# A two-layer decoder trunk: natural projection columns in groups of 512, 512 and 340, each in two half-contraction slots, with small moves in the router, the expert loop and the lowering

## The edit

The six slots of natural columns hold three groups of 512, 512 and 340 columns (the 84 and 256 of two former slots), each group as the upper and the lower half of the contraction, with a bank for each token tile. The halves of the third group are loaded by two transfers each. TensorE may begin on the second slot of layer 0 by pieces too. The router's product has the tokens on the partitions of its result, so that the transposes of it are gone. In the expert loop the gathered tokens are handed on by halves, TensorE reads the next expert's token count at the end of the one before, and VectorE lowers entry 3 of the next expert ahead of adding the results. The last output slot is lowered by VectorE, a high part of the output has another buffer, and three rounds of choosing keys move one slot later.

```diff
@@ -106,9 +106,12 @@
 
 
     NS, NP, LEAD, SLOTW = 6, 3, 4, KD * 256
-    W_IN_SLOTS = [(0, 256), (256, 256), (512, 256), (768, C_U - 768), (C_U, 256), (C_QC, 256),
-                  (C_KC, 256), (C_VC, 256)] + [(C_G + 256 * j, 256) for j in range(3 * D // 256)]
-    NIN = len(W_IN_SLOTS)
+    NATURAL = {1: [(0, 512)], 3: [(512, 512)], 7: [(1024, C_QC - 1024), (C_VC, 256)]}
+    IN_HALF = {0: (1, 0), 1: (1, 1), 2: (3, 0), 3: (3, 1), 6: (7, 0), 7: (7, 1)}
+    TURNED = {4: C_QC, 5: C_KC}
+    TURNED.update({8 + j: C_G + 256 * j for j in range(3 * D // 256)})
+    NIN = len(IN_HALF) + len(TURNED)
+    assert C_QC - 1024 + 256 <= 512 and NIN == 20
     NADA = 6 * D // 256
     KH = KD // 2
     F_CHUNKS = [(512 * j, min(512, FE - 512 * j)) for j in range((FE + 511) // 512)]
...
-        return ("vector" if key[0] in ("gate", "up", "down") else "gpsimd",)
+        return ("vector" if key[0] in ("gate", "up", "down") or key[0] == "out" and key[2] == 3 else "gpsimd",)
+    PIECEWISE = [("in", 0, 0), ("in", 0, 1)]
...
+            if j in NATURAL:
+                for t in range(TT):
+                    job({1: 0, 3: 2, 7: 6}[j] + t, "in", l, j, t)
+            if j in TURNED:
+                job(j % 2, "in", l, j)
...
+                else:
+                    eng.wait_ge(half_used, len(NATURAL) * l + list(NATURAL).index(IN_HALF[j][0]) + 1)
...
                 i = PLACE[key[0], key[2], key[3]] % NS
                 return (SPLIT0 + i) % NP if i < NP else i
-            return SPLITS.index(key) % NP
+            return NP if key[0] == "out" and key[2] == 1 else SPLITS.index(key) % NP
...
                 c = slice(i * n // pieces, (i + 1) * n // pieces)
                 last = eng.tensor_tensor(low_of(key)[:, c], ring[:, slot(key), c], high_of(key)[:, c].bitcast(F32), ALU.subtract)
-                if key == ("in", 0, 0) and i < pieces - 1:
+                if key in PIECEWISE and i < pieces - 1:
                     last.then_inc(first_low, 1)
             last.then_inc(low[w], 1)
...
+                elif kind == "in" and j in TURNED:
+                    d = columns(s, w_in[l], TURNED[j], 256)
                 elif kind == "in":
-                    d = columns(s, w_in[l], *W_IN_SLOTS[j])
+                    group, h = IN_HALF[j]
+                    total, at = sum(w for _, w in NATURAL[group]), 0
+                    for c0, w in NATURAL[group]:
+                        if at > 0:
+                            d.then_inc(loaded[s], 16)
+                        d = sp.dma_start(place(s, total, KH)[:, :, at:at + w],
+                                         w_in[l][KH * P * h:KH * P * (h + 1), c0:c0 + w].rearrange("(k p) n -> p k n", p=P))
+                        at += w
...
@@ -1117,7 +1141,8 @@
                         for i, part in enumerate((xnh, xnl)):
                             last = mm(ps[:, b0 + k // 4, (k % 4) * P:(k % 4 + 1) * P], part[:, t, k * P:(k + 1) * P], sel[:, t, :],
                                       t == 0 and i == 0, t == 1 and i == 1)
-                last.then_inc(gathered, 1)
+                    if k % 4 == 3:
+                        last.then_inc(gathered, 1)
...
+                        if (kind, ch) == ("gate", 0):
+                            pe.wait_ge(xg_ready, 2 * e + h + 1)
                         wait_split(pe, (kind, "moe", ch, h), e)
...
                 last_down()
...
-                for j, (c0, w) in enumerate(W_IN_SLOTS):
-                    if (l, j) != (0, 0):
+                for j in range(NIN):
+                    if ("in", l, j) not in PIECEWISE:
                         wait_split(pe, ("in", l, j))
-                    wait_free(pe, "in", l, j)
-                    wt, b = pair_tile(("in", l, j), w), bank("in", l, j)
-                    for m in range(2):
-                        for k in range(KD):
-                            if j == 0 and m == 0:
-                                wait_h(l, 0, k)
-                                if l == 0 and k < KD - 2 and k % 2 == 0:
-                                    pe.wait_ge(first_low, k // 2 + 1)
-                                if l == 0 and k == KD - 2:
-                                    wait_split(pe, ("in", 0, 0))
-                            if j <= 4 or j == 7:
-                                last = mm3(b[:, m * 256:m * 256 + w], tokens(k, slice(m * P, (m + 1) * P)), [x[:, k, :] for x in wt], k == 0, k == KD - 1)
-                            else:
+                    if j in TURNED:
+                        wait_free(pe, "in", l, j)
+                        wt, b = pair_tile(("in", l, j), 256), bank("in", l, j)
+                        for m in range(2):
+                            for k in range(KD):
                                 last = mm3(b[:, m * T:(m + 1) * T], [x[:, k, m * P:(m + 1) * P] for x in wt], tokens(k, slice(0, T)), k == 0, k == KD - 1)
-                    last.then_inc(full_of("in", l, j), 1)
+                        last.then_inc(full_of("in", l, j), 1)
+                    else:
+                        group, h = IN_HALF[j]
+                        w = sum(n for _, n in NATURAL[group])
+                        wt = pair_tile(("in", l, j), w, KH)
+                        for t in range(TT):
+                            if h == 0:
+                                wait_free(pe, "in", l, group, t)
+                            for kk in range(KH):
+                                k = KH * h + kk
+                                if j < 2 and t == 0:
+                                    wait_h(l, 0, k)
+                                if ("in", l, j) in PIECEWISE and t == 0:
+                                    if kk < KH - 1:
+                                        pe.wait_ge(first_low, (KH - 1) * j + kk + 1)
+                                    else:
+                                        wait_split(pe, ("in", l, j))
+                                last = mm3(bank("in", l, group, t)[:, 0:w], tokens(k, slice(t * P, (t + 1) * P)), [x[:, kk, :] for x in wt], k == 0, k == KD - 1)
+                            if h == 1:
+                                last.then_inc(full_of("in", l, group, t), 1)
+                        if h == 0:
+                            last.then_inc(half_used, 1)
...
-                        last = mm(bank("route", l)[0:E, 0:T], wroute[:, k, :], hraw[:, k // 2, (k % 2) * T:(k % 2 + 1) * T], k == 0, k == KD - 1)
+                        for t in range(TT):
+                            at = (k % 2) * T + t * P
+                            last = mm(bank("route", l)[:, t * E:(t + 1) * E], hraw[:, k // 2, at:at + P], wroute[:, k, :],
+                                      k == 0 and t == 0, k == KD - 1 and t == TT - 1, skip_group_check=True)
                     last.then_inc(full_of("route", l), 1)
-                    wait_read(pe, "route", l)
-                    wait_free(pe, "route_turned", l)
-                    for t in range(TT):
-                        last = pe.transpose(bank("route_turned", l)[:, t * E:(t + 1) * E], lgT[:, t * P:(t + 1) * P], ident[0:E, 0:E])
-                    last.then_inc(full_of("route_turned", l), 1)
...
+                    tokens_here = pe.alloc_register("tokens_here")
+                    pe.reg_load(tokens_here, tokens_of[0:1, 0:1])
                     with nc.Fori(0, E, engines=[pe.engine], hint_back_edge=True) as e:
-                        pe.wait_ge(xg_ready, e + 1)
                         for t in range(TT):
                             last = pe.transpose(ps[:, 3, t * P:(t + 1) * P], sel[:, t, :].bitcast(F32), ident)
                         last.then_inc(sel_turned, 1)
-                        pe.br_cond(has_few(pe, e), on_true="pe_few_tokens", on_false="pe_many_tokens")
+                        pe.br_cond(pe.snap(tokens_here) <= P, on_true="pe_few_tokens", on_false="pe_many_tokens")
                         with nc.body("pe_few_tokens", valid_engines=[pe.engine]):
                             few_tokens(e)
                             pe.br("pe_expert_end")
                         with nc.body("pe_many_tokens", valid_engines=[pe.engine]):
+                            pe.wait_ge(xg_ready, 2 * e + 2)
                             unit("moe", e)
+                            pe.reg_load(tokens_here, tokens_of[0:1, bass.ds(e + 1, 1)])
...
-                        c0, w = W_IN_SLOTS[j]
-                        copy_out(key, natP[:, :, c0:c0 + w], pairs(b, w))
+                    if j in NATURAL:
+                        for t in range(TT):
+                            wait_full(act, "in", l, j, t)
+                            b = bank("in", l, j, t)
+                            c0, w = NATURAL[j][0]
+                            last = act.activation(natP[:, t, c0:c0 + w], b[:, 0:w], ACT.Copy)
+                            if j == 7:
+                                last = act.activation(vc[:, t, :], b[:, w:w + 256], ACT.Copy)
+                            last.then_inc(free_of("in", l, j, t), 1)
...
```

(71 more changed lines are left out.)

15 lines of the change are left out of this document (5 added, 10 removed).

## What the kernel has to compute

```python
def reference(x, c, positions, w_ada, ...):        # x 1x256x1024 f32, 2 layers
    cond = silu(c)
    for layer in range(2):
        sh1, sc1, gt1, sh2, sc2, gt2 = split(cond @ w_ada[layer] + b_ada[layer], 6)
        h = rmsnorm(x, gain0) * (1 + sc1) + sh1
        # q_a 384, lat 128, k_rope 16, q_idx 256, k_idx 64, w_idx 4, u_pool 256,
        # q_c 256, k_c 256, v_c 256, gates 3072
        proj = h @ w_in[layer]
        y_a = indexed_top_k_attention(...)         # top 64 keys of each query
        y_b = multiscale_pool(u_pool)
        y_c = stick_breaking_attention(q_c, k_c, v_c)
        g_a, g_b, g_c = split(sigmoid(gates), 3)
        y = (g_a * (y_a @ w_br_a) + g_b * (y_b @ w_br_b) + g_c * (y_c @ w_br_c)) @ w_out[layer]
        x = x + gt1 * rmsnorm(y, gain1)
        h = rmsnorm(x, gain2) * (1 + sc2) + sh2
        if layer == 0:
            y = (silu(h @ w_gate) * (h @ w_up)) @ w_down       # inner width 2816
        else:                                                  # 8 experts, top 2, width 1408
            y = moe_swiglu(h, w_router, w_gate_e, w_up_e, w_down_e)
        x = x + gt2 * rmsnorm(y, gain3)
    return x
```

## Where the time went without the edit

| what | value |
|---|---|
| measured, median of 3 | 1211.08 us (1209.78 to 1211.12) |
| the profiled execution, its own time | 1209.36 us |
| its span, mean granted clock | 1207.4 us, 0.953 |
| TensorE busy | 1106.8 us (92%) |
| VectorE, ScalarE, GpSimd busy | 813.1, 664.8, 342.3 us |
| TensorE in 90 to 120 us, clock 1.00 | 30.00 us busy, 261 matmuls, mostly of 256 columns |
| layer 1 projection in 490 to 545 us | TensorE busy in all of it |
| router product in layer 1, from 683.15 us | 5.67 us; its turned result is copied at 689.79 us |
| first gather, from 694.52 us; the expert loop's first matmuls | at 706.55 us |
| DMA in 840 to 1207 us | 0.82 busy, 286 GB/s |

### Its profile

One profiled execution on the slowest core, in us unless ns is written; L12 is line 12 of the kernel. 1 busy time (PEld: TensorE's weight loads), 2 busy tenths in 40 slices (PEclk: granted clock), 3 DMA queues, 4 the chain that ended last, 5 costly groups with the idle time before them and its releaser, 6 DMA issues.

```text
span 1207.4 us, 18116 instructions
## 1 busy us (share of the span) xinstructions
PE 1106.8 (92%) x7016; PEld 987.1 (82%) x7017; DVE 813.1 (67%) x847; ACT 664.8 (55%) x702; POOL 342.3 (28%) x293
## 2 busy tenths in 40 slices
PE   2699899889999998999998689799899999999996
PEld 2699889879988996998997468699787878787885
DVE  6585767768766876427227567544678797979796
ACT  2335565454332335356664557443568786868774
POOL 1678468841000003875768200000000000000000
PEclk8689899999998998899999879899999999999998
DMA  9987566349887886554344338555589898989882
GB/s 337 317 297 235 195 216 224 136 181 334 297 299 245 323 296 187 175 175 132 114 156 144 102 126 287 204 178 184 175 313 331 296 347 280 347 302 325 324 315 87
DMA packets 142460, 287.85 MB, mean 238 GB/s; under 512 B 10020, under 2 KB 69564, under 8 KB 142140
## 3 DMA queue, kind: packets, MB, share of 16 engines
q1 hardware_dynamic: 132476, 260.43, 62.8%
q0 software_dynamic: 6832, 26.22, 5.9%
q10 hardware_dynamic: 3088, 0.28, 0.2%
HBM read 285.86 MB, written 1.05 MB: 238 GB/s over the span
## 4 chain that ended last, share of the span: by engine, by line
PE 75%; DVE 11%; issue 4%; ACT 4%; DMA 3%; POOL 2%; DVEq 1%; SPq 0%; ACTq 0%; POOLq 0%
PE ps L840 73%; DVE acc L1704 3%; ACT wh L1390 2%; POOL wl L629 1%; DVE wl L629 1%; DMA ring<-in_w_up_moe 1%; DVE big L1996 1%; DMA ring<-in_w_down_dense 1%; DVE big L1864 1%; ACT xn L1577 1%; PE ps L1140 1%; DVE x L1880 1%; DMA bias<-in_b_ada 0%; PE ps L898 0%; DVE xn L1804 0%
## 5 line engine op out<-in xcount | busy, mean ns | idle before, releaser
L1390 ACT ACTIVATE wh<-ring 128x2048 fp32r<-128x2048 f32 (+3 forms) x146 | 264.9, 1825 | 166.5 <-DMA ring<-in_w_up_dense 34.1
L629 POOL TENSOR_TENSOR wl<-ring,wh 128x512 fp32r<-128x512 f32 (+2 forms) x224 | 300.2, 1375 | 142.4 <-ACT wh L1390 134.9
L840 PE MATMUL ps<-hTh,wl 128*128 128x256 f32 x976 | 274.8, 282 | 0.0
L629 DVE TENSOR_TENSOR wl<-ring,wh 128x2048 fp32r<-128x2048 f32 (+1 forms) x90 | 193.9, 2177 | 63.4 <-ACT wh L1390 63.2
L840 PE MATMUL ps<-hTh,wh 128*128 128x256 f32 x760 | 217.7, 286 | 3.6 <-DVE hTl L1684 2.1
L629 DVE TENSOR_TENSOR wl<-ring,whx 128x2048 fp32r<-128x2048 f32 (+2 forms) x90 | 182.0, 2047 | 52.4 <-ACT whx L1390 52.4
L840 PE MATMUL ps<-hTl,wh 128*128 128x256 f32 x760 | 214.8, 283 | 0.0
L1390 ACT ACTIVATE whx<-ring 128x2048 fp32r<-128x2048 f32 (+2 forms) x90 | 154.1, 1721 | 69.3 <-DMA ring<-in_w_down_dense 31.2
L840 PEld LDWEIGHTS ps<-hTh,wl 128*128 128x128 f32 x976 | 187.3, 192 | 0.0
L800 POOL TENSOR_SCALAR var<-ss 128x1 f32<-128x1 f32 (+1 forms) x17 | 4.5, 267 | 548.8 <-ACT xn L1357 548.7
L840 PEld LDWEIGHTS ps<-hTh,wh 128*128 128x128 f32 x760 | 146.8, 193 | 7.2 <-issue 6.9
(11 more groups left out here) (259 smaller groups left out, 2108.6 us busy)
## 6 DMA issues: line engine op xcount, KB each, us to landing
ring<-in_w_down_moe SPq DMA_DIRECT2D x40, 1024.0 KB, 5.0
ring<-in_w_in SPq DMA_DIRECT2D x38, 1024.0 KB, 5.2
ring<-in_w_gate_moe SPq DMA_DIRECT2D x32, 1024.0 KB, 7.1
ring<-in_w_up_moe SPq DMA_DIRECT2D x32, 1024.0 KB, 5.2
ring<-in_w_ada SPq DMA_DIRECT2D x24, 1024.0 KB, 7.4
ring<-in_w_ada POOLq DMA_DIRECT2D x24, 1024.0 KB, 7.6
ring<-in_w_gate_moe SPq DMA_DIRECT2D x16, 768.0 KB, 4.5
ring<-in_w_up_moe SPq DMA_DIRECT2D x16, 768.0 KB, 4.5
```

What stands on the lines that cost most here:

```text
L629: last = eng.tensor_tensor(low_of(key)[:, c], ring[:, slot(key), c], high_of(key)[:, c].bitcast(F32), ALU.subtract)
L840: return pe.matmul(o, a, b, start=start, stop=stop, **kw)
L1390: act.activation(high_of(key), ring[:, slot(key), 0:width(key)], ACT.Copy).then_inc(high, 1)
```

## Expected

TensorE was taken to set the pace where the projection is widened. Savings of 4 us (layer 0), 3 (layer 1), 4 (router and first gather) and 4 (experts) sum to 15 us, for 1196 us; range 1188 to 1205 us.

## On the chip

Change in run time: -1.5%.

| | median | range | runs |
|---|---|---|---|
| before | 1210.52 us | 1209.78 to 1211.12 | 4 |
| after | 1191.76 us | 1188.94 to 1194.40 | 4 |

The ratio is 0.9845, with a 95% interval of 0.9816 to 0.9873: 18.8 us faster. The profiled execution of after took 1188.94 us, and that of before 1209.36 us; the spans of their two traces, 1186.6 and 1207.4 us, differ by 20.8 us.

A forecast was written before the change was run, and what follows sets the result against it.

The forecast's parts named there:

- The step that 512 columns cost what two times 256 did, and that only the 84-column slot was bad value: Widened projection: folding the 84-column slot's 48 matmuls, 5.3 us a layer, into 340-column products saves about 3 us a layer.
- The step that layer 0 gives a part back, counted as 4 us left of 5.5: Layer 0's projection: wider groups and the start by pieces keep 4 us, as projection transfers and GpSimd's pieces are close behind.
- The steps that the router saves 2 us and the first gather by halves 2 us more: Router without transposes and their copy, product 5.67 to about 4 us: 2 us; first gathered tokens handed on by halves: 2 us.
- The step that an expert saves at most 0.9 us, seven times, of which 4 us are taken: Expert loop: 0.56 us gap and 0.33 us low-part wait attacked; 4 us taken, since transfers at 286 GB/s wait close behind.
- The steps that the output slot lowered by VectorE and the moved rounds of choosing come to nothing: Output slot's low part on VectorE and later rounds of choosing keys: both taken as nothing in the sum.
- The way to slower that the prediction held strongest: Both layers: VectorE's 2.2 us lowering before each residual, later choosing and half slots' transfers delay TensorE; 1214 us, slower chance 0.05.

## Afterwards

### Why the prediction was right, and which of its terms were not

The time and the direction were right: 1196 us was forecast, 1188 to 1205, and 1191.76 us was measured, 18.8 us (1.55%) below before, where the forecast had 15. The sum was not right in its terms. That it came near is in part luck: misses in both directions cancelled.

**The main cause.** No one part makes the 18.8 us; several do, and one takes some back. Between the two traces, the expert loop gives 5.0 us, the handing over of the first gathered tokens by halves 3.3, layer 1's projection with the wide groups 6.3 (of which 2.1 are a dip of the clock in the trace of before), and layer 0's stretch from the mixers' transposes to the second norm 4.4, while the same stretch of layer 1 takes 4.3 back. Measured alone against the kernel before, the router and expert edits gave 1198.69 us against 1211.55 (ratio 0.9889, 0.9842 to 0.9935), the wide natural groups with the start by pieces 1201.36 us against 1210.47 (0.9928, 0.9888 to 0.9968), and the moved rounds of choosing with the moved conditioning sum 1203.69 us against 1210.47 (0.9937, 0.9911 to 0.9963). With the last output slot's low part returned to GpSimd the changed kernel took 1185.65 us, 6 us less than as it is. So each of the three gains by itself. Their medians put the router and expert edits first and the wide groups, which gave the change its name, second, but the intervals overlap, so the order is not shown; and the three gains add up to 28.8 us, more than the whole with the slot on GpSimd gained.

**The step that 512 columns cost what two times 256 did, and that only the 84-column slot was bad value: right.** Starts lie 0.23 us apart at 512 columns, 0.115 to 0.117 at 256 and 0.11 at 84. With slot 3 loaded and multiplied at 256 columns instead of 84, layer 1's projection took 52.2 us, against 52.0 in another trace of the narrow products. Forecast were 3 us a layer; layer 1 gained 2.7 to 4.4 us in traces without a dip of the clock behind the narrow products. (Before's own trace had one, a granted clock of 0.68 in 4 us, so partly at 1.2 GHz, with TensorE busy all the while; so the two traces differ by 6.3 us there. Another trace of the same narrow products had it too, 0.66, and a third did not; its cause is open.) The Trainium skill, TensorE: Matmul & The Clock Gate, section "LDWEIGHTS (loading the stationary operand)", gives a weight load P / 1.2 ns for P columns of weights, which makes an estimate of 107 ns at 128. The 0.11 us between starts at 84 columns agree with a load as the floor; no run here shows the load by itself, and the profile's own record of one, 0.19 us, overlaps its neighbours. The Trainium skill, TensorE: Matmul & The Clock Gate, section "Back-to-back issue gap", gives about 131 ns a matmul for a sustained stream at 512 columns; the trace has 0.23 us, and the measurement decides.

**The step that layer 0 gives a part back, counted as 4 us left of 5.5: wrong, it gave all of it back.** The natural columns' transposes started at 101.4 us before and after. The start by pieces worked: the copy that ends the first 512 columns began at 60.22 us before and at 56.74 us after. But the rotation of the second group now waits for slot 3, and the sum over a conditioning quarter stands behind it in VectorE's order; SyncE's next loads wait for that sum. They went out at 81.73 us, against 75.31 us before. With the sum moved ahead of the rotation they went out at 70.46 us and the transposes came at 98.8 us. The step that failed was to call the transfers close behind without asking which wait releases them. VectorE's small operations show a second part of it. In VectorE's timeline of the kernel after the change:

```profile
71.99 1.32 DVE L1782 TENSOR_TENSOR rot<-natP,cs 128x16 f32<-128x16 f32 x1
...
82.07 0.23 DVE L1783 TENSOR_TENSOR rot<-natP,cs 128x80 f32<-128x80 f32 x1
```

The first ran while GpSimd was lowering (65.14 to 79.29 us), the second, five times as wide, while it was idle: 1.32 us against 0.23.

**The steps that the router saves 2 us and the first gather by halves 2 us more: right in their sum, wrong in their parts.** From the second norm's transposes to the first expert product it took 25.5 us after and 29.6 before, the 4 us that were forecast. But the halves gave 3.3 us of it (13.4 us from the first gather to the first expert product before, 10.0 after, and the same with the router and expert edits alone). The router's part, from the second norm's transposes to the first gather, went from 16.2 to 15.5 us, and over all traces it is 14.2 to 17.4 us with the old product and 15.5 to 17.8 with the new one. Its 2 us are shown by no run. The new product took 4.7 us where about 4 was forecast (5.67 before).

**The step that an expert saves at most 0.9 us, seven times, of which 4 us are taken: right in size, a little low, and not as described.** An expert took 54.00 us where it took 54.56; the loop took 483.6 us after 488.6, and 482.4 us with the router and expert edits alone. The wait for a low part was not removed but moved one entry on (0.33 to 0.37 us). The gap of 0.56 us ahead of the first product went, and where the token count is now read 0.65 us of issue stands, in place of a wait of 0.31 us for VectorE. That transfers stand close behind did not take the gain back.

**The steps that the output slot lowered by VectorE and the moved rounds of choosing come to nothing: wrong on both, with opposite signs.** With the rounds the edit also moved a conditioning sum of 2.9 us, which had stood between the rounds and a softplus that TensorE waited for: 3.2 us of wait, and a mean granted clock of 0.74 of 2.4 GHz in the 20 us around it, so part of that time was spent at the lower level of 1.2 GHz. With these two moves alone the wait was 0.5 us, the clock 1.00, and the time from the first stick product to the end of the merge 6.7 us shorter. The rounds and the mask still run ahead of the softplus there, so by the trace the sum made most of it; the two were not run apart. With the output slot on VectorE, layer 1 took 151.8 us from the mixers' transposes to those of the second norm, against 147.5 before, since GpSimd's low part of the slot ahead of it took 10.00 us beside VectorE's; with the slot on GpSimd again the stretch took 146.9 us. The Trainium skill, SBUF — State Buffer, section "Who interferes with whom", says that a VectorE instruction with two inputs in SBUF contends with a GpSimd instruction that reads SBUF. Both low parts are such subtractions, and the traces agree: 10.00 us against 5.0 us for GpSimd, 3.3 against 2.2 for VectorE. The way to slower that the prediction held strongest named VectorE's load, but as its own 2.2 us, not as what it does to GpSimd.

**What no term held.** The feed-forward stage, which has no edit, took 5.3 us less in the profiled trace of after than in that of before: TensorE was idle 5.5 us in it where it had been 7.5, and busy 203.8 us where it had been 207.1, with as many matmuls. Over eight traces the stage took 209.3 to 214.6 us, before's being the longest; kernels with quite different edits took 209.5 and 209.9. I don't count it to the change. Why it differs from run to run stays open.

### What to carry to other kernels

Read a matmul's cost from the distance between starts, not from its duration: here 512 columns last 0.39 us and 256 last 0.28, but one follows the other by 0.23 and 0.115 us, so halving their number gains nothing; only filling up the 84 columns, whose starts lay as far apart as those of 256, did. Before an idle engine is given the work of a busy one, look for a place in the trace where both do such work side by side: VectorE's help with one slot cost GpSimd more than the slot. Where loads sit in an ordered queue, a gain on the compute engine reaches the end only if the wait that releases the next load comes earlier too. And where an edit that reorders an engine's work gains, list what stood ahead of the awaited instruction before and after: here the part named in the plan was not the part that had left.

### What the runs showed that I had not expected

GpSimd beside VectorE takes twice its time for a slot's low part (10.00 us against 5.0), and VectorE's rotation of 16 columns took 1.32 us where one of 80 took 0.23. A wait of 3.2 us on TensorE came with a granted clock of 0.74 over 20 us, and a conditioning sum that no term of the forecast named stood in front of it. The same instructions of the feed-forward stage differ by 5.3 us from one trace to the next, more than most of the single effects that were sought here.
